# A mixture-of-experts router that reads turned raw rows: the norm scale moved from the rows into router weights and logits

## The edit

The inverse root and the modulation leave the transposed rows. TensorE transposes `res` itself, half a tile as soon as its residual is added. ScalarE and VectorE copy a bank of four pieces with one instruction each. The modulation's scale is multiplied into a copy of the router weights once, on GpSimd (`w_scaled`). The shift's product with the router weights is a constant per expert: eight matmuls of two columns each (`shift`), one copy, one matmul that adds the four partial sums and spreads them over the partitions (`shifts`), and one addition into `brb`, the bias. The logits are the router's sum times the inverse root plus this constant, one instruction as before. `mean` and `inverse` are now separate calls at other places, `choose(2)` is cut in two, and `turn(3)` stands ahead of the first ranks.

```diff
@@ jobs
         out_jobs(1)
+        j_shift = psum.job(7, "dve")
         part_job(0)
+        j_shifts = psum.job(7, "dve")
         log_job(0)
@@ GpSimd
                 posm_zero.on(nc.gpsimd.memset(posm[:], 0.0))
+                slot, w_raw, _, landed = stream.tiles[router_at][0:4]
+                pool.wait_ge(stream.ready[slot], landed)
+                w_scaled_ready.on(nc.gpsimd.tensor_tensor(w_scaled, w_raw, mod2[:, KD:, 0:1].to_broadcast([P, KD, E]), ALU.mult))
                 for t in range(NT):
                     pool.wait_ge(xq_ready.sem, t + 1)
                     xn2_stored.on(pool.dma_start(xn_dram[t * P:(t + 1) * P, :], xq[t]), 16)
@@ ScalarE
-                def modulate(t):
+                def turned(t):
                     j = j_h2[t][0]
                     j.filled(act)
-                    for k in range(4):
-                        ins = nc.scalar.activation(hT2[:, k, t * P:(t + 1) * P], ps[:, j.bank, k * P:(k + 1) * P], ACT.Identity,
-                                                   bias=mod2[:, k, 0:1], scale=mod2[:, KD + k, 0:1])
-                    j.empty(ins)
+                    j.empty(nc.scalar.activation(hT2[:, 0:4, t * P:(t + 1) * P], bank(j.bank).rearrange("p (k n) -> p k n", k=4),
+                                                 ACT.Copy))
                 for t in range(NT):
                     square(t)
-                    modulate(t)
+                    turned(t)
+                    root(t)
                     spread(t)
@@ VectorE
-                    n2_mean.wait(dve)
-                    xn2_ready.on(nc.vector.tensor_scalar(xnt[:, t, :], res[:, t, :], at, None, ALU.mult))
...
-                    for k in range(4, KD):
-                        ins = nc.vector.tensor_scalar(hT2[:, k, t * P:(t + 1) * P], ps[:, j.bank, (k - 4) * P:(k - 3) * P],
-                                                      mod2[:, KD + k, 0:1], mod2[:, k, 0:1], ALU.mult, ALU.add)
-                    j.empty(ins)
+                    j.empty(nc.vector.tensor_copy(hT2[:, 4:KD, t * P:(t + 1) * P], bank(j.bank).rearrange("p (k n) -> p k n", k=4)))
+
+                def shift():
+                    j_shift.filled(dve)
+                    j_shift.empty(nc.vector.tensor_copy(shift_part, ps[:, j_shift.bank, NT * E:NT * E + 1].to_broadcast([P, P])))
+
+                def shifts():
+                    j_shifts.filled(dve)
+                    j_shifts.empty(nc.vector.tensor_tensor(brb, ps[:, j_shifts.bank, (NT + 1) * E:(NT + 2) * E], brb, ALU.add))
+                    j_shifts.emptied_for(dve)
...
-                    j.empty(nc.vector.tensor_tensor(logit[:, t, :], ps[:, j.bank, t * E:(t + 1) * E], brb, ALU.add))
+                    n2_mean.wait(dve)
+                    j.empty(nc.vector.scalar_tensor_tensor(out=logit[:, t, :], in0=ps[:, j.bank, t * E:(t + 1) * E],
+                                                           scalar=stat[:, 4 + t:5 + t], in1=brb, op0=ALU.mult, op1=ALU.add))
@@ TensorE
                 def turn(t):
-                    pe.wait_ge(xn2_ready.sem, t + 1)
                     for b, j in enumerate(j_h2[t]):
+                        pe.wait_ge(res_ready.sem, 2 * t + b + 1)
                         j.open(pe)
                         for k in range(4):
                             at = (4 * b + k) * P
-                            mm = nc.tensor.transpose(ps[:, j.bank, k * P:(k + 1) * P], xnt[:, t, at:at + P], ident)
+                            mm = nc.tensor.transpose(ps[:, j.bank, k * P:(k + 1) * P], res[:, t, at:at + P], ident)
                         j.done(mm)
+
+                def shift():
+                    j_shift.open(pe)
+                    for k in range(KD):
+                        mm = nc.tensor.matmul(ps[QUAD * (k % 4):QUAD * (k % 4 + 1), j_shift.bank, NT * E:NT * E + 2], w_router[:, k, :],
+                                              mod2[:, k, :], start=k < 4, stop=k >= 4)
+                    j_shift.done(mm)
+
+                def shifts():
+                    j_shift.emptied_for(pe)
+                    j_shifts.open(pe)
+                    j_shifts.done(nc.tensor.matmul(ps[:, j_shifts.bank, (NT + 1) * E:(NT + 2) * E], shift_part,
+                                                   cst[:, C_ID3:C_ID3 + E], start=True, stop=True))
...
                 w_router = take(pe)
+                shift()
+                w_scaled_ready.wait(pe)
                 router_part(0)
                 output(2, range(4))
+                shifts()
                 logits(0)
...
                 logits(2)
+                turn(3)
                 pe.wait_ge(route.sem, 2)
                 j_rank.open(pe)
                 for t in range(3):
                     ranks(t)
-                turn(3)
                 router_part(3)
```

More of the change, by code:

```diff
@@ L294, in build @@
         add_panel(A["w_out"][0], KD, 2, 0, D)
+        router_at = len(stream.tiles)
         add(rows(A["w_router"][0]), KD, E)
@@ L1231, in square, with root @@
                     n2_sum.on(nc.scalar.activation(sq2, res[:, t, :], ACT.Square, accum_out=stat[:, t:t + 1]))
+                def root(t):
                     act.wait_ge(n2_mean.sem, 2 * t + 1)
@@ L1273, in output, with mean @@
                         res_ready.on(nc.vector.tensor_tensor(res[:, t, cols], res[:, t, cols], prod[:, h, :], ALU.add))
-                def normalise(t):
+                def mean(t):
                     at = stat[:, 4 + t:5 + t]
@@ L1278, in normalise, with inverse, turned @@
                     n2_mean.on(nc.vector.tensor_scalar(at, stat[:, t:t + 1], 1.0 / D, EPS, ALU.mult, ALU.add))
+                def inverse(t):
+                    at = stat[:, 4 + t:5 + t]
                     dve.wait_ge(n2_root.sem, t + 1)
                     n2_mean.on(nc.vector.reciprocal(at, at))
-                    n2_mean.wait(dve)
-                    xn2_ready.on(nc.vector.tensor_scalar(xnt[:, t, :], res[:, t, :], at, None, ALU.mult))
-                def modulate(t):
+                def turned(t):
                     j = j_h2[t][1]
                     j.filled(dve)
-                    for k in range(4, KD):
-                        ins = nc.vector.tensor_scalar(hT2[:, k, t * P:(t + 1) * P], ps[:, j.bank, (k - 4) * P:(k - 3) * P],
-                                                      mod2[:, KD + k, 0:1], mod2[:, k, 0:1], ALU.mult, ALU.add)
-                    j.empty(ins)
+                    j.empty(nc.vector.tensor_copy(hT2[:, 4:KD, t * P:(t + 1) * P], bank(j.bank).rearrange("p (k n) -> p k n", k=4)))
[6 more added lines that the diff above has]
+                    j_shifts.emptied_for(dve)
                 def router_part(t):
@@ L1299, in logits, with pick @@
                     j.filled(dve)
-                    j.empty(nc.vector.tensor_tensor(logit[:, t, :], ps[:, j.bank, t * E:(t + 1) * E], brb, ALU.add))
+                    n2_mean.wait(dve)
+                    j.empty(nc.vector.scalar_tensor_tensor(out=logit[:, t, :], in0=ps[:, j.bank, t * E:(t + 1) * E],
+                                                           scalar=stat[:, 4 + t:5 + t], in1=brb, op0=ALU.mult, op1=ALU.add))
                     j.emptied_for(dve)
                 def choose(t):
+                    pick(t)
+                    mark_members(t)
+                def pick(t):
                     step(nc.vector.max(top8[:, t, :], logit[:, t, :]))
@@ L1309, in choose, with mark_members @@
                         idxf[:, t, :].unsqueeze(2).to_broadcast([P, TOPK, E]), ALU.is_equal))
+                def mark_members(t):
                     step(nc.vector.tensor_reduce(member[:, t, :], oh[:, t].rearrange("p k e -> p e k"), AX.X, ALU.add))
@@ L1317, in _ @@
                 output(0)
-                normalise(0)
-                modulate(0)
+                turned(0)
+                mean(0)
                 output(1)
+                shift()
                 router_part(0)
-                normalise(1)
+                inverse(0)
+                shifts()
                 logits(0)
-                modulate(1)
+                turned(1)
+                mean(1)
                 choose(0)
@@ L1327, in _ @@
                 router_part(1)
-                normalise(2)
+                inverse(1)
                 logits(1)
-                modulate(2)
+                turned(2)
+                mean(2)
                 choose(1)
                 router_part(2)
+                inverse(2)
                 output(3)
                 logits(2)
-                choose(2)
-                normalise(3)
-                modulate(3)
+                pick(2)
+                turned(3)
+                mean(3)
+                mark_members(2)
                 router_part(3)
+                inverse(3)
                 logits(3)
@@ L1381, in router_part @@
                         q = k % 4
-                        mm = nc.tensor.matmul(ps[QUAD * q:QUAD * q + QUAD, j.bank, t * P:(t + 1) * P], w_router[:, k, :],
```

(1 more changed line is left out.)

5 lines of the change are left out of this document (3 added, 2 removed).

## The program it belongs to

```python
h = h + g1 * (mix_x @ w_out)                               # res, 512 x 1024
xn = h * rsqrt(mean(h * h, axis=-1) + EPS) * norm_mlp_w
xt = xn * (1.0 + sc2) + sh2                                # modulated, sc2 and sh2 have 1024 elements
logits = xt @ w_router + b_router                          # 512 x 32
top_vals, top_idx = top_k(logits, 4)
weights = softmax(top_vals)
# each token goes through its four experts (SwiGLU, 1024 wide); the results are summed with these weights
```

## Where the time went without the edit

| what | value |
|---|---|
| median of three runs | 2274.9 us |
| time of the profiled execution | 2273.99 us |
| its span, first to last instruction | 2272.1 us |
| mean granted TensorE clock | 0.983 of full speed |
| TensorE matmuls busy | 2170.1 us (96%) |
| VectorE busy | 839.6 us (37%) |
| ScalarE busy | 465.8 us (20%) |
| GpSimd busy | 219.8 us (10%) |
| HBM traffic | 257 GB/s over the span |
| changed block | 272.97 to 350.85 us of the span |

### Profiler output for the unedited kernel

How to read it: one execution, slowest core, us unless ns; L and a number is a source line. 1 busy time by engine, 2 the same in 40 slices (tenths; PEclk the granted TensorE clock), 3 DMA queues, 4 the chain that set the end, 5 groups by cost and what they waited for, 6 DMA issues and landing times. The chain is left out here.

```text
span 2272.1 us, 34422 instructions
## 1 busy us (share of the span) xinstructions
PE 2170.1 (96%) x14209; PEld 1010.1 (44%) x14209; DVE 839.6 (37%) x1585; ACT 465.8 (20%) x863; POOL 219.8 (10%) x269
## 2 busy tenths in 40 slices
PE   5999887999999999999999996999999999999998
PEld 2434542344444545543444433474445444444443
DVE  1142546722332323322233445302375013566533
ACT  2030322110111101110011102120145011655630
POOL 1000002111111111111111312000000000000000
PEclk9999997999999999999999998999999999999999
DMA  9957128999999999999999996322210221122100
GB/s 373 347 189 282 59 89 342 411 416 415 409 413 413 414 411 415 417 412 418 418 410 420 419 420 222 132 93 86 74 37 1 81 86 53 47 76 93 74 37 37
DMA packets 107105, 565.98 MB, mean 249 GB/s; under 512 B 17289, under 2 KB 29366, under 8 KB 73218
## 3 DMA queue, kind: packets, MB, share of 16 engines
q1 hardware_dynamic: 84086, 512.93, 56.4%
q0 software_dynamic: 19728, 50.02, 6.2%
q10 hardware_dynamic: 3228, 2.17, 0.3%
HBM read 545.61 MB, written 37.62 MB: 257 GB/s over the span
## 5 line engine op out<-in xcount | busy, mean ns | idle before, releaser
L2102 PE MATMUL ps<-ring,xeT 128*32 128x512 f32 x6144 | 680.1, 594 | 2.2 <-DMA ring<-in_w_gu 1.7
L2102 PEld LDWEIGHTS ps<-ring,xeT 128*32 128x32 f32 x6144 | 244.3, 110 | 404.1 <-issue 392.2
L2072 PE MATMUL ps<-ring,mT 128*32 128x512 f32 x2048 | 320.1, 594 | 3.4 <-DVE mT L1874 3.4
L2080 PE MATMUL ps<-ring,mT 128*32 128x256 f32 x2048 | 250.2, 381 | 0.0
L1787 ACT ACTIVATE mT<-mT 128x768 f32<-128x768 f32 x32 | 27.0, 844 | 862.7 <-DVE mT L1851 862.7
L1851 DVE TENSOR_TENSOR mT<-ps,spread_bias 128x768 f32<-128x768 f32 x32 | 30.6, 957 | 445.9 <-PE ps L2102 445.9
L2080 PEld LDWEIGHTS ps<-ring,mT 128*32 128x32 f32 x2048 | 109.6, 110 | 96.4 <-issue 91.7
L2072 PEld LDWEIGHTS ps<-ring,mT 128*32 128x32 f32 x2048 | 118.8, 110 | 57.0 <-issue 15.1
L3227 PE MATMUL ps<-hT_late,ring 128*128 128x512 f32 x256 | 113.8, 605 | 0.7 <-issue 0.7
L379 PE MATMUL ps<-hT_late,ring 128*128 128x512 f32 x256 | 110.3, 592 | 1.1 <-ACT hT_late L2362 1.1
L3240 PE MATMUL ps<-hT_late,ring 128*128 128x512 f32 x256 | 110.5, 592 | 0.0
(11 more groups left out here) (442 smaller groups left out, 2239.9 us busy)
## 6 DMA issues: line engine op xcount, KB each, us to landing
ring<-in_w_gu SPq DMA_DIRECT2D x128, 2048.0 KB
ring<-in_w_down SPq DMA_DIRECT2D x128, 1024.0 KB, 28.9
y_scratch<-zeros POOLq DMA_DIRECT2D x1, 20352.0 KB, 100.2
ring<-in_even_w_in SPq DMA_DIRECT2D x18, 1024.0 KB, 8.3
ring<-in_w_ada SPq DMA_DIRECT2D x32, 512.0 KB, 8.5
ring<-in_odd_w_in SPq DMA_DIRECT2D x32, 512.0 KB, 5.2
ring<-in_w_ada SPq DMA_DIRECT2D x8, 1024.0 KB, 19.7
ring<-in_w_in SPq DMA_DIRECT2D x8, 1024.0 KB, 18.3
```

What stands on the lines that cost most here:

```text
L2072: mm = nc.tensor.matmul(quad(b, 2 * q + n), acted(k, q, src), w[:, kk, n * BANK:(n + 1) * BANK], start=first, stop=last)
L2080: mm = nc.tensor.matmul(quad(b + 1, c, 256), acted(k, 2, src), w[:, kk, c * 256:(c + 1) * 256], start=first, stop=last)
L2102: mm = nc.tensor.matmul(quad(q, c), left(q), part_columns(w, c), start=start, stop=stop)
```

## Timing with the edit

The kernel needs nearly the same time, 0.18% more.

| | before | changed |
|---|---|---|
| median, 20 runs each | 2274.45 us | 2278.64 us |
| ratio to before | | 1.0018, 95% interval 1.001 to 1.0026 |
| time of the profiled execution | 2273.99 us | 2277.76 us |
| its span | 2272.1 us | 2275.9 us |
| mean granted clock | 0.983 | 0.983 |

The change costs 0.18%, some 4.1 us (2.3 to 5.9 by the interval). That lies inside the stated range and within the 0.3% that were called no difference, but twenty runs a side tell it from zero, and it is over three times the 1.2 us of the prediction's sum. The mechanism is close to the one that stood among the rivals as the slower one. The range held because it had been drawn around that rival too, not because the sum was right.

What follows compares the result with a forecast made beforehand. The prediction took TensorE to bound the experts' stage and tile 3's store to end the router's block. It summed +1.1 - 0.9 + 0 + 1.0 = +1.2 us, a median of 2276.1 us, range 2271.5 to 2280.5.

Steps and rivals of the forecast that it cites:

- TensorE sets the time behind the router: Experts' stage: TensorE is busy throughout and transfers keep up, so a first expert d us earlier or later moves the end by d.
- First part, 1.1 us: While the output projection runs: `shift` adds 0.4 us and `shifts` 0.7 us on TensorE, +1.1 us (0.6 to 1.6).
- GpSimd's multiplication hidden: First part: scaling the router weights on GpSimd costs nothing unless it takes beyond 17 us.
- Store issued 0.9 us sooner: Second part, router's last pass: the store of tile 3 is issued 0.9 us earlier (0.4 to 1.4).
- The loads come 2.7 us later: SyncE's two 2 MB loads wait behind `turn(3)` for the ranks that release them, so they start 2.7 us later.
- The store keeps its 4.7 us: Store of tile 3 beside the loads: still 4.7 us from issue to landing, bounds 2.9 and 8.2.
- The biases' load behind the traffic, 1.0 us: Start of the next block: the biases' load queues behind the late loads, +1.0 us, bounds 0 and 1.75.
- the late loads: Rival: store of tile 3 and biases come behind the later loads, store served last; +3.7 us, 2278.6 us, chance 0.25.
- The store ends the block: End of the router's block: the landing store of tile 3 ends it, with VectorE's chain 0.8 us short of it.
- The engines' end as the block's end: Rival: VectorE's chain, not the store, ends the block, so its 3.55 us gain counts; -2.4 us, 2272.5 us, chance 0.12.
- served last: Part of the late-loads case: the store lands after the loads' traffic, 3.5 us later than in the sum.
- The clock: Rival: transposes in TensorE's pause delay the clock's fall; sum +0.8, 2275.7 us, or 2274.2 into the next block; chance 0.13.

Runs made afterwards that it cites:

- e12_all: e9 and e10 in one, so the two loads come with the first gather and ScalarE issues the store of tile 3; ratio to the kernel before 0.9975.
- e9: e6 with the store of tile 3 issued by ScalarE as in e8; ratio to the kernel before 0.9999.
- e2: Kernel before with only the transposes of tile 3 moved ahead of the ranks of tiles 0 to 2, so the loads are released late; ratio 1.0025.
- e1: Changed kernel with the ranks of tiles 0 and 1 back ahead of the transposes of tile 3, releasing the loads early; ratio to the kernel before 1.0014.
- e8: e1 plus the constant's job on the partial sums' bank, and ScalarE instead of GpSimd issuing the store of tile 3; ratio to the kernel before 0.9997.
- e6: e1 plus the constant's job on the partial sums' bank, and GpSimd's store wait moved as in e7; ratio to the kernel before 0.9999.
- e7: Kernel before, but GpSimd waits for the stores only ahead of the next block's first gather; ratio 1.0001.
- e11: Kernel before with the two 2 MB loads issued only with the first gather of the next block; ratio 0.9996.
- e3: Changed kernel, but SyncE issues the last two loads only when tile 3's scaled rows are written, together with the store; ratio to the kernel before 1.003.
- e10: e1 plus the constant's job on the partial sums' bank, with the two loads issued only with the first gather; ratio to the kernel before 0.9992.

## Looking back

### Why the prediction was right or wrong, step by step

- **TensorE sets the time behind the router, so a shift of the first expert is a shift of the end.** Held as far as the medians can tell. The trace's 3.9 us at the first expert are 4.2 us in the medians, and in e12_all 4.5 us earlier (5.0 less 0.5 for the first part) gave a ratio of 0.9975, 5.7 us, with an interval of 3.0 to 8.7. In the other ten kernels too the shift in the trace lies within the interval of the medians, though seven of these intervals hold zero as well. In single executions the experts' stage took between 1020.3 us (e9) and 1029.7 us (e2), so the spans of two traces could not have shown it.
- **First part, 1.1 us.** 0.99. `shift` 0.24 instead of 0.4, `shifts` 0.68 as worked out.
- **GpSimd's multiplication hidden.** Held: it took 0.61 us at 284.49 and was done 17.3 us ahead of its use.
- **Store issued 0.9 us sooner.** 1.37 us; half a microsecond of small steps (the router's product started 2.71 us behind S instead of 2.99, and the inverse ended sooner). VectorE's chain gained 3.8 instead of 3.55.
- **The loads come 2.7 us later.** 2.5 us.
- **The store keeps its 4.7 us.** This is the step that failed. It landed after 8.7 us, beyond the 6 us by which the prediction itself would call its picture wrong. It read that loads and store had ended together at about 349 in the trace before. By queue it is otherwise: 113 of the 116 packets from 348 to 350 are the store's, and the loads' last one ended at 348.4. The prediction also saw that the loads would now come later, and still took the store's duration as what stays. What stays in most of these kernels is the stretch from the loads' issue to the store's landing, as both together fill the DMA engines and the store comes out last. From the first of the two loads to the store's landing it was 14.1 us before, 14.2 changed, 14.4 in e1, 13.5 in e2, 14.3 in e8, while the store's own issue moved from 9.4 us behind that load to 2.5. The 8.7 - 4.7 = 4.0 us are by far the largest miss of a term.
- **The biases' load behind the traffic, 1.0 us.** 0.14 in the changed kernel: as the block can't end before the store has landed, and the store lands behind the loads, none of their traffic is left then. The two terms exclude each other here, and the sum had both, one at zero and one at 1.0. The rival of the late loads had this right. Where the block does end early (e9), the term is 2.7 us.
- **The store ends the block.** Held, and more firmly than its 0.8 us of evidence: a drain of the issuing engine does it as well (e6, e7). The forecast that VectorE's chain is close behind in the kernel before held too: in e11 it ends the block 1.3 us earlier.
- **The sum.** From the predicted 1.2 us to the 3.9 of the traces: the first part -0.1, the store's issue -0.5, its time to the landing +4.0, the biases -0.9, and from the transposes of the biases to the first expert, where nothing was expected, +0.2 (9.79 us before, 10.00 now). The medians landed in the range although the largest term was mis-sized by 4.0 us, since two others erred the other way and the range reached to the rival's 2278.6. That is luck as far as the sum goes.
- **The rivals.** The late loads were put at +3.7 us and 0.25; by its place, its point of decision (over 5.6 us) and its size this is what happened: 3.9 us. Only its "served last" is not what the packets show: the store takes turns, and comes last since it starts late and its packets are small. The engines' end as the block's end (0.12) fell with e6. The clock changed little: it fell 2.1 us behind S before and 1.7 behind S now, and the router's product of tile 3 took 1.08 us in both kernels. The transposes of tile 3, now ahead of the fall, took 0.65 and 0.66 us instead of 1.97 together.

### What to carry to other kernels

A small store that a block's end waits for should have no large load in flight beside it: in these kernels its landing was then set more by when the loads were issued than by its own issue. Before a duration is carried over from a trace, look by queue at what else moved during it. Before an instruction is moved past another, look for what else hangs on the one that is passed: here two calls changed places on TensorE, and with them went the release of 4 MB of loads. And a shorter chain is worth something only if it ends the stage: first take what ends it (the store, the drain, the traffic) off, then shorten the chain.

### What the runs showed of the hardware

- A 512 KB store takes 2.7 to 3.0 us alone and 4.6 to 11.2 us beside loads of 4 MB, and lands 13.5 to 15 us after loads that were issued 2.5 to 9.4 us ahead of it, whenever it was issued itself and by whichever queue, GpSimd's or ScalarE's (11.4 us in e3, where the loads were 0.2 us ahead; 16.2 in e9, where the biases' loads came on top).
- The queues' packets alternate about one for one, whatever their size: 41 of 16 KB to 40 of 4 KB in e2 from 352 to 354, 62 to 56 in the changed kernel. The store's first packet comes 2.0 to 4.8 us after its issue beside the loads, and 1.1 us after it alone (e10).
- GpSimd's drain at a block's end lasts until its last transfer has landed (7.17 us in e6, 4.85 in e7, with no wait in the program); ScalarE's took 0.16 us with its store under way (e8).
- With nothing outstanding that the block waits for, the change of blocks takes 0.26 to 0.27 us behind the last engine (e9, e11, e12), as at the boundary ahead.
- What stays open is why the store's first packet comes so late beside the loads.
